# Residual rows of the output stage in four buffers of their own, and four state buffers for longer

**Profiler page.** How to read it: one execution, slowest core, us unless ns; L and a number is a source line. 1 busy time by engine, 2 the same in 40 slices (tenths; PEclk the granted TensorE clock), 3 DMA queues, 4 the chain that set the end, 5 groups by cost and what they waited for, 6 DMA issues and landing times.

```text
span 1602.8 us, 28838 instructions; the slowest of 8 cores (1592.1 to 1602.8 us)
## 1 busy us (share of the span) xinstructions
PE 1465.2 (91%) x9526; PEld 756.2 (47%) x9526; DVE 809.4 (50%) x1474; ACT 586.6 (37%) x982; POOL 559.7 (35%) x590
## 2 busy tenths in 40 slices
PE   2899979989998688999979998889999998999998
PEld 1456435544543443445434565454445454444443
DVE  3455676464642443444445355776554235444345
ACT  2222275662421353342443221675734124302102
POOL 2665446460443110111114574467435431000001
PEclk9899999999999898999979999999999999999999
DMA  9577762646888789999967673346355156535422
GB/s 234 97 161 122 116 119 35 130 77 145 169 212 172 174 173 172 180 169 179 165 171 173 151 149 66 69 87 119 54 118 87 29 96 143 84 58 80 64 43 112
DMA packets 168630, 198.59 MB, mean 124 GB/s; under 512 B 7662, under 2 KB 152302, under 8 KB 168314
## 3 DMA queue, kind: packets, MB, share of 16 engines
q0 software_dynamic: 92544, 106.31, 44.2%
q1 hardware_dynamic: 75946, 90.45, 18.7%
HBM read 265.68 MB, written 39.31 MB: 190 GB/s over the span
## 4 chain that ended last, share of the span: by engine, by line
PE 76%; DMA 7%; DVE 6%; issue 5%; ACT 3%; POOL 2%; SPq 0%; DVEq 0%; ACTq 0%; POOLq 0%
PE ps L470 63%; PE ps L750 4%; DMA xin<-xp 3%; DMA wbuf<-w_in 2%; DMA S32s<-sret 2%; DVE td L1740 1%; PE ps L568 1%; PE ps L580 1%; PE ps L956 1%; PE ps L991 1%; POOL ta L2180 1%; PE ps L888 1%; DVE yv L1725 1%; ACT v_bf L1291 1%; DVE xs L1484 1%
## 5 line engine op out<-in xcount | busy, mean ns | idle before, releaser
L470 PE MATMUL ps<-actT,wbuf 128*128 128x512 bf16 x2304 | 527.2, 387 | 14.2 <-DMA wbuf<-w_in 4.7
L470 PE MATMUL ps<-wbuf,actT 128*128 128x512 bf16 x1536 | 355.9, 382 | 12.4 <-ACT ta L1352 3.4
L470 PEld LDWEIGHTS ps<-actT,wbuf 128*128 128x128 bf16 x2304 | 224.9, 99 | 289.8 <-issue 41.6
L470 PE MATMUL ps<-wbuf,rT 128*128 128x512 bf16 x1024 | 232.6, 384 | 3.7 <-ACT e_s L1155 3.6
L470 PEld LDWEIGHTS ps<-wbuf,actT 128*128 128x128 bf16 x1536 | 148.2, 98 | 180.0 <-issue 21.9
L1987 DVE SCALAR_TENSOR_TENSOR rT<-ps,ta 128x512 bf16<-128x512 f32 x128 | 88.6, 692 | 164.4 <-ACT ta L1450 164.4
L470 PEld LDWEIGHTS ps<-wbuf,rT 128*128 128x128 bf16 x1024 | 98.3, 99 | 122.6 <-issue 13.2
L1450 ACT ACTIVATE ta<-ps 128x512 f32<-128x512 f32 x128 | 76.4, 597 | 207.5 <-PE ps L470 207.5
L2114 POOL TENSOR_TENSOR Ab<-wtab,chant 128x1152 bf16<-128x1152 bf16 x64 | 133.8, 2121 | 47.3 <-PE ps L750 35.7
L2007 DVE TENSOR_TENSOR merged<-ps,merged 128x512 f32<-128x512 f32 x128 | 88.1, 690 | 113.9 <-PE ps L470 112.9
L1740 DVE TENSOR_TENSOR td<-ps,cs 128x512 f32<-128x512 f32 x128 | 79.7, 684 | 15.8 <-PE ps L470 10.3
(11 more groups left out here) (236 smaller groups left out, 1887.9 us busy)
## 6 DMA issues: line engine op xcount, KB each, us to landing
wbuf<-w_in POOLq DMA_DIRECT2D x40, 1024.0 KB, 13.9
S32s<-sret SPq DMA_DIRECT2D x32, 512.0 KB, 7.3
srs<-S32s SPq DMA_DIRECT2D x32, 512.0 KB, 7.5
wbuf<-w_up POOLq DMA_DIRECT2D x16, 1024.0 KB, 12.4
wbuf<-w_dn POOLq DMA_DIRECT2D x16, 1024.0 KB, 9.8
xin<-xp SPq DMA_DIRECT2D x24, 512.0 KB, 7.5
Kb<-ck POOLq DMA_DIRECT2D x16, 512.0 KB, 10.1
Vb<-cv POOLq DMA_DIRECT2D x16, 512.0 KB, 11.8
```

The costliest lines, as they stand in the source:

```text
L470: ins = pe.matmul(out, lhsT(kc), rhs(kc), start=kc == 0, stop=kc == 7)
```

**Old kernel.**

| | before |
|---|---|
| time, median of 3 runs | 1605.55 us (1605.03 to 1607.12) |
| profiled execution: its time / span of its slowest core | 1604.35 us / 1602.8 us |
| spans of the 8 cores | 1592.1 to 1602.8 us |
| TensorE busy | 1465.2 us (91%) |
| VectorE, ScalarE, GpSimd busy | 809.4, 586.6, 559.7 us |
| chain of waits: TensorE / DMA / VectorE | 76% / 7% / 6% |

**Task.**

```python
x = x + merged @ w_out                       # the output stage; x is read again as the residual
h2 = _rmsnorm(x, g_ffn)
x = x + jnp.square(jax.nn.relu(h2 @ w_up)) @ w_down

# retention of the samples, for each of 128 samples and 4 heads a 256 x 256 state:
o = jnp.einsum('bhij,bhjv->bhiv', scores, vc) + jnp.einsum('bhid,bhdv->bhiv', qc, s) * q_decay
s = s * chunk_decay + jnp.einsum('bhjd,bhjv->bhdv', kc * k_decay, vc)
```

**Modification.** The residual rows get four buffers `xo` of their own, in the memory of `eT` (the probabilities of the cross-attention, dead once its last matmul has run). Rows 0 to 3 are issued at the steps after `IT_CO`, rows 4 to 7 at the first four steps of the output stage, each once the row four before it has been added. `xin` now holds only rows for a norm. So the two state buffers in its place serve on to half 25, and the first two rows of the next tile, which were issued as the FFN began, are issued at FFN step 57, after those two buffers' last stores.

```diff
-STATE_BUF = [(2, 3, 1, 0)[i % 4] if i < 14 else i % 2 for i in range(2 * SB)]
+STATE_BUF = [(2, 3, 1, 0)[i % 4] if i < 26 else (1, 0)[i % 2] for i in range(2 * SB)]
+N_ROW = STATE_IT[25] - IT_FFN + 1
...
     eT = [tile("eT%d" % h, [2, NT], BF16, at=r_at + 16384 + 4096 * h) for h in range(4)]
+    xo = [tile("xo%d" % i, [D], at=r_at + 16384 + 4096 * i) for i in range(4)]
...
-        XL += [("p", u, "h", c) for c in range(NC) if u] + [("p", u, "x", c) for c in range(NC)]
+        XL += [("p", u, "h", c) for c in range(NC) if u]
...
-                i = XI[P + ("x", c)]
-                dve.wait_ge(xld[i % 2].s, xld[i % 2].at(P + ("x", c)))
+                dve.wait_ge(xold[c % 4].s, xold[c % 4].at(u, c))
...
-                    dve.tensor_tensor(merged[:, c, H(j)], PS[BANK[key]], xin[i % 2][:, H(j)], ALU.add).then_inc(
+                    dve.tensor_tensor(merged[:, c, H(j)], PS[BANK[key]], xo[c % 4][:, H(j)], ALU.add).then_inc(
...
+        def load_again(u, c):
+            if c < 4:
+                sp.wait_ge(mm.s, mm.at("p", u, "ox", 3, NC - 1))
+            else:
+                sp.wait_ge(d_out.s, d_out.at("p", u, "out", 1, c - 4))
+            t0 = c * 128 + u * NT
+            sp.dma_start(out=xo[c % 4], in_=xp[t0:t0 + 128, :]).then_inc(xold[c % 4].s, xold[c % 4].hit(u, c))
...
             if last:
                 sp.wait_ge(d_out.s, d_out.at("s", "ret"))
-                for c in range(2):
-                    load_x(P + ("x", c))
...
-                    if it in (28, 30):
-                        k = 2 + (it - 28) // 2
-                        sp.wait_ge(stst[k].s, stst[k].at(STATE_LAST[k]))
-                        load_x(P + ("x", k - 2))
-                if IT_OUT <= it < IT_FFN - 2:
-                    load_x(P + ("x", it - IT_OUT + 2))
+                if IT_CO < it <= IT_CO + 4:
+                    load_again(u, it - IT_CO - 1)
+                if IT_OUT <= it < IT_OUT + 4:
+                    load_again(u, it - IT_OUT + 4)
...
-                for c in range(2):
-                    load_x(("p", u + 1, "h", c))
                 for n, gr in enumerate(GR):
                     samples_at(IT_FFN + n)
+                    if n == N_ROW:
+                        for c in range(2):
+                            sp.wait_ge(stst[2 + c].s, stst[2 + c].at(STATE_LAST[2 + c]))
+                            load_x(("p", u + 1, "h", c))
```

More of the change, by code:

```diff
@@ L320, in program @@
     xld = [counter("x_loaded%d" % i, 16) for i in range(2)]
+    xold = [counter("x_again_loaded%d" % i, 16) for i in range(4)]
     rowld = counter("gain_row_loaded", 16)
@@ L2264, in load_x @@
                 before = XL[i - 2]
[L2265 to L2268, removed]
+                sp.wait_ge(d_norm.s, d_norm.at(before, "xs"))
             t0 = key[-1] * 128 + (key[1] * NT if key[0] == "p" else 0)
```

**Forecast.** The prediction took TensorE to be fed late by transfers in three stretches. Gains of 7 us in the second tile and 14 us in the first sum to 21 us: 1605.55 - 21 = 1584.5, rounded to 1585 us, range 1573 to 1597 us.

**Effect.** Run time went down by 1.4%.

The kernel after the change took 1581.79 us, the median of four runs, against 1605.55 us for the kernel before. The ratio is 0.9858 with a 95% interval of 0.9836 to 0.9881: faster by 1.4%, which is 22.8 us of 1606. The profiled execution took 1581.22 us, with a span of 1579.7 us on its slowest core, core 2; before it was core 1 with 1602.8 us. The mean span of the eight cores fell from 1597.3 to 1572.4 us.

What follows compares the result with a forecast made beforehand.

Steps and rivals of the forecast that it cites:

- The second tile: Output stage of the second tile: the residual wait goes whole, 6 us and a little of the clock, 7 us.
- The first tile: First tile's output stage and FFN start: of 26.7 us of TensorE standing still, 14 us come back.
- about half of the gain turns into later waits: First tile, 625 to 860 us, DMA share 0.88: TensorE arrives earlier but meets the same weights, states and caches.
- the state load of 22.41 us at the FFN's start: First tile, start of the FFN: a state's landing of 22.41 us, listed in the chain of waits.
- The slower side: Four early rows, 2 MB, delay states and weights: first tile loses 10 us, second gains 7, 1609 us; chance of slower 0.03.

**Why the prediction was right, and where two of its terms were not.**

The main cause of the measured outcome is that TensorE hardly stands still any more, around the first tile's output stage, for residual rows and for retention states, and that both waits had to go together. On one core the two waits there were 14.6 + 6.9 = 21.5 us and are 3.3 + 0.5 = 3.8 us; the mean of all cores fell from 20.8 to 4.3 us. From the first rotary product of the first tile to its last residual sum the mean of the eight cores fell from 398.7 to 378.6 us, by 20.1 us. With the row buffers alone it fell by 5.3 us (to 393.4), with the state buffers alone by 4.6 us (to 394.1). The two single gains sum to 9.9 us; the other 10 us come only when both are there. Over the whole kernel the joint part is smaller, since single gains lie in other stretches too: the times fell by 5.5 us with the rows alone, 10.4 us with the states alone and 22.8 us with both, and the mean span of the cores, on one chip, by 8.9, 9.1 and 23.1 us (the last with four state buffers only until the FFN begins).

**The forecast: 1585 us, faster.** Measured: 1581.8 us. The direction, the place (the stretches in which TensorE is fed late) and the size of the sum were right. Two of its terms were mis-sized, in opposite directions, by 5.8 us too much and 8.6 us too little; that the sum still came within 4 us is luck.

**The second tile: 7 us were expected; 1.2 us were measured.** The forecast took all idle time of a 52 us window, 6.4 us, and a little of the clock, as the price of late residual rows, because a landing of 10.44 us stood in the chain of waits. After the change the window still has 4.9 us of idle time and a granted clock of 0.93. The idle time was for the most part that of the last rows' norms, which follow one another with nothing left to multiply: of the 5.2 us behind norms, these 3.7 us remained. The late residual row had cost TensorE the other 1.5 us. The sums' stretch was already 34.5 us on four of the eight cores before, and it is 34.5 us on all of them after. A landing in the chain that overlaps with TensorE's work is not a price; the forecast said so for the first tile and forgot it for the second.

**The first tile: 14 us were expected; 22.6 us were measured** (7.3 ahead of the output stage, 12.8 in it, 2.5 in the FFN). The step that failed is "about half of the gain turns into later waits", which was read from a DMA share of 0.88 in the FFN. Where most of the gain lay, ahead of and in the output stage, the transfers were not at a limit. Ahead of it they moved 203 GB/s at a share of 0.92 before and 232 GB/s at 1.03 after; in it, 163 GB/s became 220 GB/s. They had been held back by when they were issued. The Trainium skill, Perfetto Trace Analysis, section Identifying the Most-Contended Engine, warns against judging DMA by how busy it is, "since 16 DMA engines make occupancy misleading". These windows agree: a share of 0.92 left room for 29 GB/s more.

The direction of that step holds where it was read, in the FFN, but little was at stake there. A window of 235 us of it has a share of 0.88 and 169 GB/s after the change as before. On one core the state wait of the FFN fell by 5.7 us and the wait for the samples' probabilities rose by 2.7 us; in the mean of the cores it was 3.4 and 1.3 us. With four state buffers kept only until the FFN begins, the time was 1581.9 us, the whole gain. So the state load of 22.41 us at the FFN's start, the longest piece of DMA in the chain that the forecast listed, was worth nothing measurable.

**The clock was left out for the first tile.** In the first output stage it rose from 0.86 to 1.00, and TensorE's busy time for the same matmuls fell from 36.51 to 34.46 us: 2.1 us beside the 11.7 us of idle time.

**The slower side did not come.** The 2 MB of early rows were feared to delay the states. With the rows alone they come nearest to it: the stretch ahead of the output stage took 351.9 us in the mean where it took 350.7, which is within the spread of the cores, and the state wait grew by 5.5 us (6.5 to 12.0; 16.5 on the slowest core), which took back half of the 11.0 us that the row wait gave. How much of that is delay by the early rows was not separated from the cause told next. With four state buffers beside the rows, the state wait is 0.5 us.

Why both waits had a place: one queue issued rows and states in program order. In the kernel before, row 3 found its buffer free when the second chunk's sum was done, at 524.4 us, was issued at 528.63 us behind a state's store and load, and landed 16.88 us later, when VectorE had wanted it for 14.7 us. These are the queue's and VectorE's lines of the kernel before (core 1; start us, us; `srs` is where states are stored, `sret` where they are loaded from):

```profile
526.90 0.39 SPq L2283 DMA_DIRECT2D srs<-S32s  x1
527.39 1.15 SPq L2275 DMA_DIRECT2D S32s<-sret  x1
528.63 18.73 SPq L2271 DMA_DIRECT2D xin<-xp  x3
545.67 1.29 DVE L1967 TENSOR_TENSOR merged<-ps,xin 128x512 f32<-128x512 f32 x2 [14.71 <-DMA xin<-xp]
```

While TensorE waited for row 3, the state loaded at 527.39 us had time to land: ScalarE cast it without waiting for it, and TensorE waited only 0.95 us for the cast. With the row buffers alone, the load at this place was issued as long after the first residual sum (9.3 us), and TensorE, no longer held by the row, waited 8.4 us for the cast. This wait was 0.94 to 0.95 us on every core before, and 4.0 to 9.2 us with the row buffers alone. Take away one wait, and the work reaches the other's load before it has landed. The lines of TensorE, first of the kernel before (core 1), then with the row buffers alone (core 4):

```profile
550.26 0.35 PE L556 MATMUL ps<-qTs,Sbfs 128*128 128x4 bf16 x8 [0.95 <-ACT Sbfs L1143]
```

```profile
553.98 0.35 PE L559 MATMUL ps<-qTs,Sbfs 128*128 128x4 bf16 x8 [8.36 <-ACT Sbfs L1146]
```

Whether the order in the queue alone, without the small number of buffers, would have cost as much was not tried.

**What to carry to other kernels.**

Two late transfers in one stretch hide one another: removing either alone gained 5.3 and 4.6 us of a stretch here, removing both 20.1 us. So a small result of one half is no verdict on the whole. Where the time is that of the slowest core, read the mean of the cores beside it: the rows alone gained 5.5 us in the time and 8.9 us in the mean. Before idle time is booked as the price of a late load, ask which instruction stood at its end and whether it waited for that load; and judge transfers by their rate against the highest rate of any stretch, not by their busy share.

**What the runs showed of the hardware.**

The DMA share went above one: in the 88 us ahead of the output stage it was 1.03 at 232 GB/s after the change, where it had been 0.92 at 203 GB/s. Even before the change the first 40 us of that stretch had moved 233 GB/s at 1.00:

```profile
430.00:470.00 40.00, 40.00 (x240) 20.17 (x239) 21.85 (x49) 13.63 (x20) 19.71 (x17) 1.00 1.00 233
```

So the share of 0.92 was an average over a full part and a less full one, and did not mean that no more could be moved.

One wait of TensorE was followed by a stretch at half its clock. On core 1 of the kernel before, TensorE stood still for 11.24 us for row 3, from 537.1 to 548.3 us. The mean granted clock was 0.80 from 534 to 545 us and 0.50, the 1.2 GHz level, from 545 to 550 us; it was back at 1.00 from 556 us on. The eight transposes of a normalized row right behind the wait took 1.01 us, where they took 0.61 us at a clock of 1.00:

```profile
518.00:534.00 16.00, 16.00 (x120) 8.91 (x118) 9.69 (x14) 5.30 (x8) 4.27 (x8) 1.00 0.63 107
534.00:545.00 11.00, 3.06 (x15) 1.18 (x12) 0.00 (x0) 0.00 (x0) 0.00 (x0) 0.80 1.11 244
545.00:550.00 5.00, 1.01 (x8) 0.77 (x8) 4.33 (x7) 2.89 (x4) 0.79 (x2) 0.50 0.65 186
550.00:556.00 6.00, 5.74 (x45) 4.19 (x46) 3.38 (x5) 4.10 (x6) 0.79 (x2) 0.65 0.28 90
556.00:566.80 10.80, 10.80 (x84) 6.09 (x82) 7.15 (x10) 5.06 (x7) 2.16 (x5) 1.00 0.77 194
```

```profile
532.55 0.61 PE L481 MATMUL ps<-ident_b,xs 128*128 128x128 bf16 x8
...
548.30 1.01 PE L481 MATMUL ps<-ident_b,xs 128*128 128x128 bf16 x8 [11.24 <-DVE xs L1484]
```

The Trainium skill, TensorE: Matmul & The Clock Gate, section HAM oscillation — how this bites in real kernels, describes waits for DMA after which the engine starts again at the lower clock. This trace agrees, with 0.50 in the third line of the windows. The second line of them also shows the highest rate of transfers in these windows, 244 GB/s, while TensorE worked for 3.06 of 11 us and VectorE, ScalarE and GpSimd not at all.
